# A macaron decoder layer on eight cores: the order of the first loads, the chaining of the mixer matmuls and the split of the last down stage

### What does this kernel compute?

```python
def rmsnorm(x, g):
    inv = rsqrt(mean(x * x, -1) + 1e-6)
    return x * inv * g

def swiglu(h, w_gate, w_up, w_down):            # 1024 -> 2816 -> 1024
    return (silu(h @ w_gate) * (h @ w_up)) @ w_down

x = x + 0.5 * swiglu_1(rmsnorm(x, norm_ffn1))
h = rmsnorm(x, norm_mix)
B, C, u, p = split(h @ w_in, 4)                 # 512 channels each
conv = B * causal_depthwise_conv3(C * u)        # carried state for the sample tokens
pool = per_group_linear(trailing_mean(p, 2/4/8/16) - p) * pool_scale
x = x + concat(conv, pool) @ w_out
x = x + 0.5 * swiglu_2(rmsnorm(x, norm_ffn2))
y = rmsnorm(x, norm_final)                      # also returned: new conv and pool states
```

### What was edited?

The first weights are issued when the identity is there, where they waited for the first x tile. The gain of the first norm comes as a 4 KB column tile and is spread over the partitions by eight f32 matmuls on PE. x3 to x6 move to the GpSimd queue between the weights; x7 waits for the first down piece. The first two groups are cut into stretches of one, two or four tiles. The fillers are more, shorter, and placed only in gaps that the scheduler's model shows. The scheduler's model of the transfers is replaced by a single line of 285 bytes per ns. In the mixer, the first pool projection comes behind all four convolution channels' matmuls, and it and the weight fold are held behind the last named projection matmul. The outputs of tiles 13 to 15 are multiplied by the gain ahead of their statistics. The last down stage runs all but its last two chunks first, and then the last two, piece by piece.

```diff
-NFILL = 18
+NFILL = 60
+FILL_GAP = 250
+RATE = 285
+FIRST_CUTS = [[((0, 1), (1, 2), (2, 3), (3, 4)), ((0, 2), (2, 3), (3, 4)), ((0, 2), (2, 4))],
+              [((0, 1), (1, 2), (2, 4)), ((0, 2), (2, 4)), ((0, 2), (2, 4))]]
...
+            t, _, o = min(((max(free[e], at[o]) + (FILL_GAP if o.lazy else 0), o.gidx, o)
+                           for e in self.ENGS for o in ready[e]), key=lambda z: z[:2])
...
+                small = o.nbytes < 10000
+                line = line if small else max(line, free[e] + (1500 if e == "pool" else 700)) + o.nbytes / RATE
+                o.done = free[e] + 2200 if small else line + 1300
...
     load_x(0)
-    load_gbc(0, norm_ffn1)
+    P.op("act", lambda e: e.dma_start(out=gcol[:, :], in_=norm_ffn1[:, :]),
+         writes=[("gcol",)], dma=True, c=420, nbytes=4096)
     load_x(1)
     load_x(2)
-    load_x(3)
-    load_first("g", 0, after=(xload[0],))
+    for h in range(2):
+        def spread(e, h=h):
+            ins = None
+            for q in range(4):
+                ins = e.matmul(ps[6 + h][:, q * 128:(q + 1) * 128],
+                               lhsT=gcol[:, 4 * h + q:4 * h + q + 1].to_broadcast([128, 128]),
+                               rhs=idf[:, :], start=True, stop=True)
+            return ins
+        P.op("pe", spread, reads=[("gcol",), ("idf",)], writes=[("ps", 6 + h)], c=1800)
+        P.op("dve", lambda e, h=h: e.tensor_copy(out=gbc[:, 0, h * 512:(h + 1) * 512], in_=ps[6 + h][:, 0:512]),
+             reads=[("ps", 6 + h)], writes=[("gbc", 0)], c=690)
+    load_first("g", 0, after=(ident,))
     load_first("u", 0)
+    load_x(3, eng="pool")
     for tt in range(4):
         norm(tt, 0, pe=True)
     load_first("g", 1)
     load_first("u", 1)
     load_x(4, eng="pool")
-    load_x(5, eng="pool")
     load_first("g", 2)
     load_first("u", 2)
-    for jj in range(3):
-        load_first("d", jj)
-    load_x(6, after=(first_ops[("u", 2)],))
-    for tt in range(7, NT):
+    load_x(5, eng="pool")
+    load_x(6, eng="pool")
+    load_first("d", 0, after=(xload[3],))
+    load_first("d", 1, after=(xload[3],))
+    load_first("d", 2, after=(xload[3],))
+    load_x(7, after=(first_ops[("d", 0)],))
+    for tt in range(8, NT):
         load_x(tt)
     for i in range(NFILL):
-        P.op("pe", warm_up, reads=[("idb",)], writes=[("ps", 5)], c=8 * (107 if i < 7 else 56))
+        P.op("pe", warm_up, reads=[("idb",)], c=4 * (107 if i < 4 else 56), lazy=True)
...
             P.op("pe", pe_fn, reads=[("ring", slot, 2 * pr), ("ring", slot, 2 * pr + 1)] + [("hT", tt) for tt in G["tiles"]],
                  writes=[("ps", bank)],
-                 c=16 * MM[N])
+                 c=16 * MM[N], after=after)
...
-                reads=[("poolb", gi), ("ring", slot, gi)], writes=[("ps", 5 + dh)], c=216)
+                reads=[("poolb", gi), ("ring", slot, gi)], writes=[("ps", 5 + dh)], c=216, after=(last_win[0],))
...
-            for i in range(3):
+            for i in range(4):
                 mix_conv(g, i)
-            mix_pool_win(g)
-            mix_conv(g, 3)
+            mix_pool_win(g, (last_win[0],))
             mix_pool_fin(g)
...
+            if tt == 15:
+                P.op("dve", lambda e: e.tensor_scalar(out=xres[:, tt, :], in0=buf, scalar1=stat(k, 2), scalar2=None, op0=ALU.mult),
+                     reads=[("st", k), ("xs", i, 0), ("xs", i, 1)], writes=[("x", tt, 0), ("x", tt, 1)], c=620, after=after)
+            else:
+                P.op("act", lambda e: e.activation(out=xres[:, tt, :], in_=buf, func=AF.Copy, scale=stat(k, 2)),
...
+        early = [down(c0, n, bank, range(0, nb - 2), ()) for c0, n, bank in pieces]
+        before = tuple(early)
         for i, (c0, n, bank) in enumerate(pieces):
...
+            before = (down(c0, n, bank, range(nb - 2, nb), before),)
...
-        total = P.op("dve", lambda e: e.scalar_tensor_tensor(out=st[:, 4:5], in0=st[:, 0:1], scalar=EPS, in1=st[:, 1:2],
-                                                             op0=ALU.add, op1=ALU.add),
-                     reads=[("sl", 0), ("sl", 1)], writes=[("sl", 4)], c=100)
         P.op("dve", lambda e: e.tensor_tensor(out=gbc[:, 0, 512:1024], in0=xres[:, tt, 512:1024],
                                               in1=gbc[:, 1, 512:1024], op=ALU.mult),
-             reads=[("xl", 1), ("xl", 2), ("gbc", 1)], writes=[("xg", 1)], c=535, after=(total,))
+             reads=[("xl", 1), ("xl", 2), ("gbc", 1)], writes=[("xg", 1)], c=535)
+        P.op("dve", lambda e: e.scalar_tensor_tensor(out=st[:, 4:5], in0=st[:, 0:1], scalar=EPS, in1=st[:, 1:2],
+                                                     op0=ALU.add, op1=ALU.add),
+             reads=[("sl", 0), ("sl", 1)], writes=[("sl", 4)], c=100)
```

More of the change, by code:

```diff
@@ L37 @@
     __slots__ = ("eng", "fn", "deps", "eidx", "sig", "sem", "val", "dma", "waits", "gidx", "extra_waits",
-                 "cost", "nbytes", "done", "chain")
+                 "cost", "nbytes", "done", "chain", "lazy", "stop")
 class Prog:
@@ L48, in __init__, with op @@
         self.res = {}
-    def op(self, eng, fn, reads=(), writes=(), dma=False, after=(), c=100, nbytes=0, chain=False):
+    def op(self, eng, fn, reads=(), writes=(), dma=False, after=(), c=100, nbytes=0, chain=False, lazy=False, stop=False):
         o = Op()
+        o.lazy, o.stop = lazy, stop
         o.chain = chain
@@ L129, in release @@
                     ready[u.eng].append(u)
[L131 to L146, removed]
-        while todo:
[L149 to L166, removed]
+        while todo:
+            t, _, o = min(((max(free[e], at[o]) + (FILL_GAP if o.lazy else 0), o.gidx, o)
+                           for e in self.ENGS for o in ready[e]), key=lambda z: z[:2])
             e = o.eng
@@ L170, in schedule @@
             free[e] = t + o.cost
+            todo -= 1
+            if o.stop:
+                idle = [z for z in ready["pe"] if z.lazy]
+                todo -= len(idle)
+                for z in idle:
+                    ready["pe"].remove(z)
+                    self.order.remove(z)
+            release(o, issued[o], free[e] - 30)
             o.done = free[e]
-            todo -= 1
-            release(o, issued[o], free[e] - 30)
             if o.dma:
-                queue[e].append([o, free[e] + 700, float(o.nbytes), 0.5 if e == "pool" else 1.0])
-            else:
-                release(o, users[o], free[e])
+                small = o.nbytes < 10000
+                line = line if small else max(line, free[e] + (1500 if e == "pool" else 700)) + o.nbytes / RATE
+                o.done = free[e] + 2200 if small else line + 1300
+            release(o, users[o], o.done)
         self.byeng = out
-        move(clock + 1e6)
-        for z in landing:
-            z[1].done = z[0]
         return max(o.done for o in self.order)
@@ L258, in build_nc @@
     spl_d = din("spl", [128, 4 * SSEQ * 23])
-    norm_ffn1 = din("norm_ffn1", [D])
+    norm_ffn1 = din("norm_ffn1", [128, KC])
     ffn1_gate = din("ffn1_gate", [22, 128, 1024])
@@ L288, in build_nc @@
     wsum = nc.alloc_sbuf_tensor("wsum", [128, 4, 256], F32)
-    idf = nc.alloc_sbuf_tensor("idf", [128, 128], F32)
     idb = nc.alloc_sbuf_tensor("idb", [128, 128], BF16)
     stt = nc.alloc_sbuf_tensor("stt", [128, 32], F32)
+    gcol = SCR[:, 3424:3432]
     nhalf = nc.alloc_sbuf_tensor("nhalf", [128, 1], F32)
+    idf = SCR[:, 3552:3680]
     deps_t = nc.alloc_sbuf_tensor("deps_t", [128, 1], F32)
@@ L314, in build_nc @@
     tbuf2 = nc.alloc_sbuf_tensor("tbuf2", [128, 256], F32)
-    FFN_SCR_IDS = [("aT", b, j, h) for b in range(2) for j in range(4) for h in range(2)] + [("sg", 0), ("sg", 1)]
+    FFN_SCR_IDS = [("aT", b, j, q) for b in range(2) for j in range(4) for q in range(4)] + [("sg", 0), ("sg", 1)]
     MIX_SCR_IDS = [("mixT", b, c) for b in range(2) for c in range(8)] + [("Csb",), ("Bsb",), ("tbuf",), ("Sa",), ("Sb",)]
@@ L329, in build_nc @@
          reads=[("iot",)], writes=[("idf",)], c=230)
-    P.op("dve", lambda e: e.tensor_copy(out=idb[:, :], in_=idf[:, :]), reads=[("idf",)], writes=[("idb",)], c=230)
+    ident = P.op("dve", lambda e: e.tensor_copy(out=idb[:, :], in_=idf[:, :]), reads=[("idf",)], writes=[("idb",)], c=230)
     P.op("pool", lambda e: e.memset(nhalf[:, :], -0.5), writes=[("nhalf",)], c=90)
@@ L340, in warm_up @@
         ins = None
-        for _ in range(8):
+        for _ in range(4):
             ins = e.matmul(ps[5][:, 0:128], lhsT=idb[:, :], rhs=idb[:, :], start=True, stop=True)
@@ L353, in load_unit @@
                     writes=[("ring", slot, off + jj) for jj in range(nb)],
-                    after=after, c=900, nbytes=nb * 128 * 4096, chain=True)
+                    after=after, c=600 if nb == 1 else 900, nbytes=nb * 128 * 4096, chain=True)
     def load_ffn_part(f, b, pch, slot, off=0, after=()):
@@ L385, in load_x @@
         xload[tt] = P.op(eng, lambda e: e.dma_start(out=xres[:, tt, :], in_=src),
```

(76 more changed lines are left out.)

6 lines of the change are left out of this document (2 added, 4 removed).

### What does the profiler show before the change?

One profiled execution on the slowest core, in us unless ns is written; L12 is line 12 of the kernel. 1 busy time (PEld: TensorE's weight loads), 2 busy tenths in 40 slices (PEclk: granted clock), 3 DMA queues, 4 the chain that ended last, 5 costly groups with the idle time before them and its releaser, 6 DMA issues.

```text
span 1189.1 us, 19746 instructions; the slowest of 8 cores (1187.0 to 1189.1 us)
## 1 busy us (share of the span) xinstructions
PE 1168.4 (98%) x6836; PEld 626.0 (53%) x6836; DVE 602.0 (51%) x944; ACT 271.1 (23%) x631; POOL 166.4 (14%) x283
## 2 busy tenths in 40 slices
PE   8899999999999999999999999999999999999997
PEld 7544454454454454477776754445445445445454
DVE  3753343343443444777877756334334334344476
ACT  4611111111111112345544421111111111111233
POOL 4400000000000001335644510000000000000012
PEclk9999999999999999999999999999999999999999
DMA  9889107007005007382220537601502402400123
GB/s 207 233 127 167 22 1 106 1 1 106 1 4 78 1 1 125 64 133 37 46 55 19 95 61 120 92 1 22 86 1 32 75 1 35 73 1 1 49 111 142
DMA packets 71281, 75.31 MB, mean 63 GB/s; under 512 B 45584, under 2 KB 45584, under 8 KB 71184
## 3 DMA queue, kind: packets, MB, share of 16 engines
q0 software_dynamic: 21024, 41.95, 23.5%
q1 hardware_dynamic: 50016, 31.84, 10.6%
q10 hardware_dynamic: 144, 0.26, 0.1%
HBM read 94.15 MB, written 10.03 MB: 88 GB/s over the span
## 4 chain that ended last, share of the span: by engine, by line
PE 94%; DMA 3%; DVE 1%; issue 1%; ACT 0%; POOL 0%; POOLq 0%; SPq 0%; DVEq 0%; ACTq 0%
PE ps L529 53%; PE ps L560 27%; PE ps L633 6%; PE ps L811 5%; PE ps L656 2%; DMA xres<-xp 1%; DMA ring<-ffn_up 1%; DMA ring<-w_in 1%; ACT junk L403 0%; DVE hp L416 0%; PE ps L856 0%; POOL stt L411 0%; PE ps L440 0%; DVE wsum L719 0%; DVE scr L714 0%
## 5 line engine op out<-in xcount | busy, mean ns | idle before, releaser
L529 PE MATMUL ps<-hT,ring 128*128 128x512 bf16 (+2 forms) x3680 | 682.8, 340 | 3.2 <-ACT scr L538 1.8
L529 PEld LDWEIGHTS ps<-hT,ring 128*128 128x128 bf16 x3680 | 334.2, 98 | 333.5 <-issue 3.8
L540 DVE TENSOR_TENSOR scr<-scr,ps 128x512 bf16<-128x512 f32 (+2 forms) x230 | 134.9, 587 | 455.3 <-PE ps L529 447.1
L560 PE MATMUL ps<-ring,scr 128*128 128x512 bf16 x1488 | 354.2, 379 | 0.9 <-DVE xres L567 0.9
L567 DVE SCALAR_TENSOR_TENSOR xres<-ps,xres 128x512 f32<-128x512 f32 x406 | 275.3, 689 | 53.1 <-PE ps L560 47.1
L538 ACT ACTIVATE scr<-ps 128x512 f32<-128x512 f32 (+2 forms) x230 | 118.6, 516 | 756.4 <-PE ps L529 751.8
L560 PEld LDWEIGHTS ps<-ring,scr 128*128 128x128 bf16 x1488 | 143.6, 98 | 164.1 <-issue 2.1
L633 PE MATMUL ps<-hT,ring 128*128 128x256 bf16 (+1 forms) x864 | 93.6, 267 | 0.2 <-issue 0.2
L403 ACT ACTIVATE junk<-xres 128x1024 bf16<-128x1024 f32 x67 | 70.6, 1054 | 74.2 <-DVE xres L567 40.3
L633 PEld LDWEIGHTS ps<-hT,ring 128*128 128x128 bf16 x864 | 80.7, 98 | 11.9 <-issue 0.4
L352 POOL DMA_DIRECT2D ring<-ffn_gate x14 | 10.2, 726 | 506.2 <-PE ps L529 387.0
(11 more groups left out here) (69 smaller groups left out, 307.5 us busy)
## 6 DMA issues: line engine op xcount, KB each, us to landing
ring<-ffn_gate POOLq DMA_DIRECT2D x9, 1024.0 KB, 11.5
ring<-ffn_up POOLq DMA_DIRECT2D x9, 1024.0 KB, 16.7
ring<-ffn_down POOLq DMA_DIRECT2D x9, 1024.0 KB, 12.4
yp<-xres SPq DMA_DIRECT2D x16, 512.0 KB, 2.6
xres<-xp SPq DMA_DIRECT2D x14, 512.0 KB, 11.5
ring<-w_in POOLq DMA_DIRECT2D x4, 1024.0 KB, 13.2
ring<-w_out POOLq DMA_DIRECT2D x2, 1024.0 KB, 18.3
gbc<-norm_ffn SPq DMA_DIRECT2D x2, 512.0 KB, 11.0
```

Source lines behind the costliest of these rows:

```text
L529: ins = e.matmul(ps[bank][:, 0:N], lhsT=ring_gu(slot[0])[:, slot[1] + jj, kc, :], rhs=hT[:, kc, tok0:tok0 + N], start=(kc == 0), stop=(kc ...
L540: P.op("dve", lambda e: e.tensor_tensor(out=aT[:, buf, jj, off:off + N], in0=sg[:, sk, 0:N], in1=ps[ub][:, 0:N], op=ALU.mult), reads=[("sg ...
L560: ins = e.matmul(ps[db][:, 0:512], lhsT=aT[:, buf, jj, ti * 128:(ti + 1) * 128], rhs=ring_dn(ds)[:, do + jj, dh * 512:(dh + 1) * 512], sta ...
```

### How long did it take before?

| | before |
|---|---|
| time, median of 3 runs | 1190.91 us (1190.3 to 1191.09) |
| the profiled execution's own time | 1190.77 us |
| its span on the slowest core | 1189.1 us |
| spans of all cores | 1187.0 to 1189.1 us |
| PE busy | 1168.4 us, 98% |
| DVE, ACT, POOL busy | 602.0, 271.1, 166.4 us |
| PE in the chain that ended last | 94% |
| DMA in that chain | 3% |
| PE busy from 0 to 10, 10 to 20, 20 to 30, 30 to 40 us | 7.63, 7.79, 9.16, 7.85 us |
| granted clock, 10 to 20 us | 0.83 |
| granted clock, 1170 to 1190 us | 0.91 |

### Did it help?

About level: a run takes 0.36% less time than it did.

The changed kernel took 1186.76 us against 1190.95 us, 4.2 us less: a ratio of 0.9964 with a 95% interval of 0.9953 to 0.9976. The profiled execution has a span of 1185.3 us on its slowest core, and 1182.6 us on its fastest.

A forecast was written before the change was run, and what follows sets the result against it. TensorE is busy over almost the whole span, so only the two ends and the mixer can gain. 4 + 0.9 + 0.9 = 5.8 us, shaved to 5, gave 1186.0 us, range 1182.0 to 1190.5.

The forecast's parts named there:

- the start: Start of the kernel: terms of 3.6, 1.5 and 1.8 us add up to 6.9 us, counted as 4 us.
- the mixer: Mixer: chained matmuls can remove waits of 1.1 us on the weight fold and 0.7 us on w_in; half counted, 0.9 us.
- the tail: Last down stage, 12 matmuls in 1.90 us: half the chunks done early take about 0.9 us off the last path.
- the clock: First projection at the start: 16 matmuls took 3.45 us, later 1.91; fillers should return most of 1.5 us.
- wait behind ScalarE: Start, at 36.30 us: a 1.77 us wait for a late x tile goes, as x6 precedes the down pieces; 1.8 us.
- The early weights: Start: first weights issued some 3.5 us earlier, first projection near 12 us where it began at 15.58; 3.6 us.
- the fold's term: Mixer: PE's 1.1 us wait on the weight fold can go, counted at half together with the w_in wait.
- The other side: Start: early weights delay every x tile, in-order engines stall some 7 us, time 1194; chance of slower 0.07.

### Why was the prediction right?

The forecast was 1186.0 us, about 5 us less, from three sources: 4 us at the start, 0.9 in the mixer and 0.9 in the tail. The kernel took 1186.76 us, 4.2 us less. On the mean of the cores of two traces the three places gave 2.57, 0.64 and 0.79 us. So the three places were right, the mixer and the tail near in size, and the start was priced 1.4 us too high. That the start came so near is partly luck. Its three terms were 3.6 us for an earlier first projection, 1.5 us for the clock and 1.8 us for a wait behind ScalarE; their 6.9 us were cut to 4 by argument, without a row that gives the cut, and the two parts of the change that carry the start had no price.

- **Main cause, at the start.** On the mean of the cores 2.57 us are gained before the sample group of the first feed-forward block (84.47 to 81.90 us). Two parts of the change carry it together: the 512 KB gain broadcast is gone from the head of the x queue, and the scheduler's new transfer model gives the engines another order. With the broadcast alone put back the kernel took 0.9986 of the time before instead of 0.9964, and with the old model alone put back 0.9983; each gives up more than half of the whole gain, 2.6 and 2.3 us (95% intervals 0.9977 to 0.9996 and 0.9974 to 0.9992, against 0.9953 to 0.9976: the first just apart from it, the second just overlapping). The mean span of all cores, against the kernel before on the same chip, is clearer: these two kernels gain 1.5 and 1.9 us there, while five that undo or replace another part gain 3.0 to 4.0 us. How the two act is open in part. With the broadcast back the second x tile is squared 2.4 us later and the clock also falls on six of the eight cores; with the old model the projections wait 1.9 us for ScalarE's copies where they waited 0 to 1.3. No run separates these. The forecast named the broadcast without a price and the model not at all.
- **The early weights were over-priced.** The forecast had the first projection near 12 us and counted 3.6 us for it. It began at 13.28 to 15.14 us, 1.8 us earlier than before on the mean of the cores: the gain's 4 KB reached PE only at 5.06 to 6.92 us, and spreading them took 3.75 us. Nor is the first projection a measure of the end: with coarser cuts it began 2.0 us later and the time was the same within its interval. With the first weights held back behind the first x tile it began no later, and the mean of the cores lost nothing; the ratio was 0.9979, 1.8 us worse with overlapping intervals, so a gain on the slowest core alone stays open.
- **The clock was over-priced.** The first 16 matmuls took 3.45 us at a clock of 0.50 to 0.57, and 1.5 us were counted for its return. The clock did return to 1.00. But the kernel before with enough fillers to hold it gained 0.0005, within its interval, while its first projection came later, and the changed kernel without any filler lost 1.3 us, with overlapping intervals. On the mean of the cores the first gained 0.3 us. That PE then only waits longer for its data fits this, and was not shown by itself.
- **The wait behind ScalarE** at 36.30 us was 1.77 us on the slowest core but 0.7 us on the mean of the cores. It is gone as forecast. The load order that was named as its reason is not needed for that: with the old load order in the changed kernel it does not come back on any core, and with the new transfer model alone in the kernel before it is gone too.
- **The mixer** gave 0.64 us on the mean of the cores and 0.97 us between the slowest cores, against 0.9 forecast as half of two waits. On the slowest core the waits of 1.1 and 0.7 us became 0.7 and 0.2 us. Nearly all of the gain lies on the four cores that had waited for w_in before, 1.2 us each; the other four gained 0.1 us. That wait comes and goes with the mixer of before (8 of 24 cores in three traces) and never came with the changed one (none of 64). So the fold's term was worth little, and the match on the slowest core owes something to luck. No run undid the mixer's part alone.
- **The tail** gave 0.79 us on every core, against 0.9 forecast, by another sum, which is read from the traces. The stretch that holds the split of the last down stage gave 0.50 us, not 0.9, up to the last square. The product on VectorE, now ahead of the sum of the statistics, delays that sum by 0.18 us. Behind it 0.50 us came from where nothing was expected: GpSimd's power runs alone, 0.55 us, and not beside that product, 1.06 us. The scheduler has a share here too: with the same tail and the old model 0.44 of the 0.79 us were left.
- **The other side,** late tiles behind early weights, did not come: the second tile was squared earlier than before, at 7.0 to 9.0 us against 9.3 to 10.6 us.

### What carries over to other kernels?

A start is not priced by its first instruction: here it came from 1.2 us earlier to 2.0 us later without the end following it. Measure at a mark behind the whole start. Undo parts one by one before crediting them; of six parts undone here, four cost 0.7 to 1.8 us by ratio, none of them clear of the noise, and two, which the forecast had not priced, cost more than half of the gain each. The six losses add up to more than twice the gain, so such parts are not to be summed. Where cores get their data at different times, look at the slowest and at the mean: the mean repeats better and tells parts apart that the slowest core leaves open, and a wait on the slowest core may stand on that core alone.

### What did the runs show of the hardware?

- A transfer of 4 KB, issued at 1.07 us with the first x tile beside it, released PE at 5.06 to 5.18 us on four cores and at 6.51 to 6.92 us on the other four. The Trainium skill ("SBUF — State Buffer", "The DMA setup-cost knee") gives every transfer a fixed cost of about 2 us; here a small one took about two to three times that from its issue.
- Eight f32 matmuls of 128 columns are recorded as 16 and took 3.75 us at a granted clock of 1.00 (3.50 to 3.76 us over the cores); eight bf16 transposes of that shape took 0.61 us at the same clock.
- The eight cores of one execution reached the first matmuls of the sample group 1.9 us apart before and 2.8 us apart after, and took the same time to 0.02 us over the last 525 us.
- GpSimd's power on 128x1 took 0.55 us alone and 1.06 us beside a VectorE product of two SBUF operands of 0.69 us. The Trainium skill ("SBUF — State Buffer", "SBUF: two separate sides") says that the two share a port pair as an exclusive lock, which a VectorE operation with two SBUF inputs takes for its whole length against a GpSimd operation that reads SBUF; the trace agrees.
